# Attention mixings moved into the out projection, residual additions moved up to five halves on

## The diff under test

The two attention mixings stood behind halves 110 (inside the last value chunk) and 113; they now stand behind 112 and 115, both within the out projection's first chunk. The copies of value chunk 3 stand at 113 in place of 112. The additions of out projection chunks 0 to 3 and the squares of their sums stood one half behind each chunk's last half; they now stand 6, 4, 2 and 1 behind it (125, 131, 137, 144 in place of 120, 128, 136, 144), and the turns of chunks 0 to 2 stand at 127, 133, 139 in place of 122, 130, 138. What hangs on `ATT_AT` (copying the mixing into `y`, asking for the residual rows, splitting `y`) moves with it. Nothing else changes.

```diff
--- before.py
+++ after.py
@@ -133,14 +133,16 @@
 HIST_AT = [LEVEL_AT[0] + LEVELS + 1, LEVEL_AT[1] + LEVELS]
 LB_AT = LAST["K", 0] + 10
 REC_AT = [LAST["V", 0] + 2, LAST["V", 1] + 1]
-ATT_AT = [LAST["V", 2] + 1, LAST["V", 3] + 2]
+ATT_AT = [LAST["V", 3] + 1, LAST["V", 3] + 4]
+VALUES_AT = [LAST["V", 0] + 1, LAST["V", 1] + 1, LAST["V", 2] + 1, LAST["V", 3] + 2]
+ADD_AT = [LAST["O", _c] + _after for _c, _after in enumerate((6, 4, 2, 1))]
 assert FIRST["V", 3] == REC_AT[1] + 2
 
 H_SQUARED = [LAST["O", DC - 1] + 4, LAST["D", DC - 1] + 1]
 H_TURN = {}
 for _r, _kind in enumerate("OD"):
     for _c in range(DC):
-        H_TURN[LAST[_kind, _c] + (2 if _c == DC - 1 else (3, 7)[_r])] = (_r, _c)
+        H_TURN[LAST[_kind, _c] + (2 if _c == DC - 1 else (8 - 2 * _c, 7)[_r])] = (_r, _c)
 assert KEYS_AT == sorted(KEYS_AT) and KEYS_AT[-1] <= LAST["F", 0]
 assert LEVEL_AT[0] + LEVELS <= LEVEL_AT[1] and LEVEL_AT[1] + LEVELS <= REC_AT[0]
 
@@ -787,7 +789,7 @@
 
             for n in range(1, HALVES + 5):
                 for c in range(4):
-                    if n == LAST["V", c] + 1:
+                    if n == VALUES_AT[c]:
                         copy_values(c)
                 for i, (kind, _, c) in enumerate(OWN_TURNS):
                     if n == LAST[kind, c] + 1:
@@ -835,7 +837,7 @@
                     act.wait_ge(half_done, LAST["U", 2 * UC - 1] + 1)
                     act.dma_start(gain_row[:], gain_rows).then_inc(row_in, 16)
                 for c in range(DC):
-                    if n == LAST["O", c] + 1:
+                    if n == ADD_AT[c]:
                         square_h(0, c, T)
                     if n == LAST["D", c] + 1:
                         square_h(1, c, OWN)
```

## What the kernel has to compute

```python
# S=512, D=2048, 8 HGRN2 heads and 8 attention heads of 128, D_FF=5632, float32
a = rmsnorm(h, norm_mix)
hq, hf, hi, hg, aq, ak, av = split(a @ w_in)           # 7 parts of 1024 columns
y_hg = hgrn2_mixer(hq, hf, hi, hg, lb, hg_norm)        # gated linear recurrence
y_att = chunk_attention(aq, ak, av, rel_bias)          # softmax over this and 8 earlier chunks of 64
h = h + concatenate([y_hg, y_att]) @ w_out
h = h + conv_ffn(rmsnorm(h, norm_ffn), w_up, conv_w, conv_b, w_down)
h = h + sigmoid(rmsnorm(h, norm_ple) @ w_ple_gate) * (p @ w_ple_proj)
return rmsnorm(h, final_norm)
```

## The kernel as it stood

| | |
|---|---|
| time before, median of 3 | 962.53 us (960.64 to 1054.55) |
| profiled execution, its own time | 960.23 us |
| its span, slowest core (all cores) | 958.4 us (954.5 to 958.4) |
| TensorE busy | 917.6 us, 96% |
| VectorE busy | 673.7 us, 70% |
| ScalarE busy | 584.7 us, 61% |
| HBM read | 239.77 MB, 251 GB/s over the span |

### One profiled run, no edit

How to read it: one execution, slowest core, us unless ns; L and a number is a source line. 1 busy time by engine, 2 the same in 40 slices (tenths; PEclk the granted TensorE clock), 3 DMA queues, 4 the chain that set the end, 5 groups by cost and what they waited for, 6 DMA issues and landing times.

```text
span 958.4 us, 10908 instructions; the slowest of 8 cores (954.5 to 958.4 us)
## 1 busy us (share of the span) xinstructions
PE 917.6 (96%) x4122; PEld 628.8 (66%) x4122; DVE 673.7 (70%) x764; ACT 584.7 (61%) x748; POOL 103.3 (11%) x76
## 2 busy tenths in 40 slices
PE   7999999999999999999999999999999998999985
PEld 6776677777888888888865555555665554444442
DVE  4867656565663433222379899999999998999986
ACT  5754455555222122121367798888888896878875
POOL 0000000000000000000000033343332324000011
PEclk8999999999999999999999999999999998999998
DMA  8995445563222254385499999999999999999992
GB/s 264 315 299 203 178 173 202 194 219 137 83 88 89 88 160 153 129 268 207 146 317 295 337 344 345 332 336 342 345 330 342 343 333 341 343 342 337 337 340 85
DMA packets 35663, 241.02 MB, mean 251 GB/s; under 512 B 4502, under 2 KB 4886, under 8 KB 7446
## 3 DMA queue, kind: packets, MB, share of 16 engines
q1 hardware_dynamic: 35085, 238.95, 73.6%
q10 hardware_dynamic: 525, 1.36, 0.5%
HBM read 239.77 MB, written 0.52 MB: 251 GB/s over the span
## 4 chain that ended last, share of the span: by engine, by line
PE 69%; DVE 12%; DMA 10%; ACT 3%; issue 2%; SPq 1%; POOL 1%; ACTq 0%; DVEq 0%; POOLq 0%
PE bank L1308 10%; PE bank L1310 10%; PE bank L1309 10%; DVE ring_lo L892 9%; DMA ring<-in_weights 9%; PE bank L1294 6%; PE bank L1296 6%; PE bank L1295 6%; PE bank L1256 5%; PE bank L1258 5%; PE bank L1257 5%; ACT w_hi L598 2%; PE bank L1440 1%; DMA h<-in_x_own 1%; PE bank L1323 1%
## 5 line engine op out<-in xcount | busy, mean ns | idle before, releaser
L892 DVE TENSOR_TENSOR ring_lo<-ring,w_hi 128x1024 fp32r<-128x1024 f32 x380 | 466.2, 1265 | 160.7 <-ACT w_hi L598 159.1
L598 ACT ACTIVATE w_hi<-ring 128x1024 fp32r<-128x1024 f32 x380 | 391.6, 1057 | 244.8 <-PE bank L1296 98.5
L1308 PE MATMUL bank<-w_hi,n_hi 128*66 128x512 f32 x352 | 139.4, 396 | 2.5 <-DVE n_lo L1099 2.1
L1309 PE MATMUL bank<-w_hi,n_lo 128*66 128x512 f32 x352 | 138.3, 393 | 0.0
L1310 PE MATMUL bank<-ring_lo,n_hi 128*66 128x512 f32 x292 | 114.8, 393 | 0.0
L565 POOL TENSOR_TENSOR tap<-tap,tap 128x256 f32<-128x256 f32 x22 | 45.4, 2064 | 632.4 <-DVE tap L1109 631.4
L1294 PE MATMUL bank<-w_hi,a_hi 128*128 128x512 f32 x256 | 101.4, 396 | 0.0
L1295 PE MATMUL bank<-w_hi,a_lo 128*128 128x512 f32 x256 | 99.6, 389 | 0.0
L892 DVE TENSOR_TENSOR spare_lo<-spare,w_hi 128x1024 fp32r<-128x1024 f32 x56 | 69.4, 1263 | 34.8 <-ACT w_hi L598 34.6
L1256 PE MATMUL bank<-a_hi,w_hi 128*128 128x512 f32 x224 | 89.7, 401 | 0.4 <-DVE ring_lo L892 0.4
L1323 PE MATMUL bank<-w_hi,f_both 128*128 128x512 f32 x172 | 78.2, 455 | 11.9 <-DVE ring_lo L892 10.5
(11 more groups left out here) (208 smaller groups left out, 1179.3 us busy)
## 6 DMA issues: line engine op xcount, KB each, us to landing
ring<-in_weights SPq DMA_DIRECT2D x192, 1024.0 KB, 12.6
spare<-in_weights SPq DMA_DIRECT2D x27, 1024.0 KB, 13.1
xs<-in_x SPq DMA_DIRECT2D x8, 512.0 KB, 11.5
bias<-in_bias SPq DMA_DIRECT2D x1, 1056.0 KB
ring<-in_weights SPq DMA_DIRECT2D x4, 256.0 KB, 9.1
ring<-in_weights SPq DMA_DIRECT2D x2, 512.0 KB, 10.8
spare<-in_weights SPq DMA_DIRECT2D x2, 512.0 KB, 32.1
h<-in_x_own ACTq DMA_DIRECT2D x1, 528.0 KB
```

Of the source, the lines that this page charges most:

```text
L598: nc.scalar.activation(high_part(n), raw(n), ACT.Copy).then_inc(hi_ready, 1)
L892: nc.vector.tensor_tensor(low_part(n), raw(n), high_part(n).bitcast(F32), ALU.subtract).then_inc(lo_ready, 1)
L1308: nc.tensor.matmul(out, x_hi[:, kt, t0:t1], hi, start=kt == 0, stop=False)
L1309: nc.tensor.matmul(out, x_lo[:, kt, t0:t1], hi, start=False, stop=False)
```

## Timing with the edit

Change in run time: -0.15%.

| | before | after |
|---|---|---|
| median of all runs on the first chip | 962.32 us (20 runs) | 960.09 us (20 runs) |
| ratio, 95% interval | | 0.9985 (0.9978 to 0.9991) |
| profiled execution | 960.23 us | 958.48 us |
| spans of the eight cores | 954.5 to 958.4 us | 953.8 to 956.7 us |

The change makes the kernel faster by 0.15%, some 1.4 us. The prediction had 2.5 us. The medians count every run, also slower ones of up to 1055.82 us in which the cores of a die ran at a lower granted clock, and the ratio leaves those out.

What follows compares the result with a forecast made beforehand. From about 478 us the weight stream was taken to bound the kernel. DMA idle falling 3.5 and 1.5 us, less 2 to 3 us returning, was called net 3 us; from about 961 it predicted 958.5 us, range 955.5 to 962.5.

Steps and rivals of the forecast that it cites:

- the first addition waits for the rows: Out projection: rows land at 494.24 us; VectorE and ScalarE stand before the first residual addition, so weight splitting stands too.
- TensorE's lost 3.0 us: Behind the second mixing: nine halves end at about 494.9 us, TensorE goes on at 497.97; 3.0 us lost.
- the first gap: Weight stream stopped from 474 to 476 us, ring full and TensorE freeing no buffer; DMA idle to fall by 3.5 us.
- the second gap: Weight stream at share 0.71 from 505 to 510 us, from TensorE's late frees; DMA idle to fall by 1.5 us.
- the 3 us that were named beside them: Net DMA idle time saved over both gaps less the dry queue, claimed the same as TensorE's lost wait.
- the mixings' place: Experiments' theory: moving mixings gains nothing; rival: value stage ending 3.5 us earlier and freed buffers give the gain; no chance given.
- a dry queue near 487 us: Weight stream: buffers freed early are filled and the queue runs dry, so about 2 to 3 us of idle come back.
- nothing new is waited for behind the mixings: Between the mixings TensorE has two or three halves against some 2 us of copies and splitting: no new stall, at most 1 us.
- the rows land by 497 us: Residual rows, 11.3 us after the request, land at 497 us at the latest, before the addition near 498: no wait.

## Looking back

### Why the prediction was right in direction and too large

The main cause of the measured gain is that VectorE no longer waits for the residual rows at the first addition of the out projection. Before, they landed too late on four of the eight cores, which waited 2.5 to 2.8 us and reached the last addition 1.6 to 1.9 us late, counted from the first mixing. Moving only the additions, their squares and the turns, with the mixings where they had been, gave the full ratio of 0.9985 (0.9976 to 0.9994). Asking for the rows 3.8 us later in the kernel before made all eight cores wait 3.8 to 6.5 us and the time 0.62% longer (0.38 to 0.86%); in the kernel after nearly the same delay left waits of 1.0 us at most and the ratio at 0.9986 (0.9976 to 0.9996).

Point by point:

- **That the first addition waits for the rows, and TensorE with it: right on the core that was read, not on all.** The page shows the slowest core, one of the four that wait. The spans before average 957.6 us on the four that waited and 955.7 us on the four that didn't; after, all eight average 955.2 us. The time is that of the slowest core, and a core that never waited took 957.7 us before, only 0.7 us less than the slowest; so the gain is less than what a waiting core wins.
- **That TensorE's lost 3.0 us are the price: the term that was mis-sized.** It was taken whole, from the end of nine halves behind the second mixing (494.9 us) to the next matmul in the chain of waits (497.97 us). But TensorE wasn't idle all that time: the chain of waits went through ScalarE and VectorE there and doesn't list what TensorE did beside it. TensorE's own rows on core 1 before (start us, us, what, idle us before it):

```profile
494.45 0.40 PE L1310 MATMUL bank<-ring_lo,y_hi 128*66 128x512 f32 x1
495.00 0.47 PE L1499 MATMUL bank<-ident,h 66*128 66x66 f32 x4 [0.15 <-DVE h L1047]
496.14 0.44 PE L1308 MATMUL bank<-w_hi,y_hi 128*66 128x512 f32 x1 [0.67 <-DVE ring_lo L892]
...
497.35 0.39 PE L1310 MATMUL bank<-ring_lo,y_hi 128*66 128x512 f32 x1
497.97 0.45 PE L1308 MATMUL bank<-w_hi,y_hi 128*66 128x512 f32 x1 [0.23 <-DVE spare_lo L892]
```

  From 496.14 us it did a tenth half, six matmuls or 1.4 us of work, so of the 3.0 us some 1.6 were lost. The stretch from the first mixing to the last addition says the same: 60.4 us on core 1 and 58.8 on core 0, which didn't wait. The wait of VectorE was 2.5 us, and part of it cost nothing, since TensorE went on with the halves that had been split ahead. On a core that doesn't wait TensorE has no gap in this stage: 24 halves of 1.39 us and three turns of 0.22 us are 34.0 us, and from the first addition to the last core 0 took 34.1. A stage that ends 1.6 to 1.9 us earlier, on the waiting cores alone, is near the 1.4 us that were measured.
- **That DMA idle time falls by 3.5 us in the first gap and 1.5 us in the second, less 2 to 3 us near 487 us: the second gap went the other way.** These terms add up to 2 to 3 us, not to the 3 us that were named beside them. Measured as the mean of the eight cores, one execution each (idle time is a window's length less its DMA busy time), the value stage ended 3.5 us earlier as forecast, but DMA idle time fell only from 13.2 to 10.4 us between 455 and 480 us, rose from nothing to 1.1 us between 480 and 500 us, and rose from 2.2 to 3.7 us between 500 and 515 us, where a fall of 1.5 us had been forecast. From 455 to 560 us it is 15.6 us in place of 15.9. That the forecast of 2.5 us came near the measured 1.4 is in part luck: an oversized wait and a second gap of the wrong sign stand in it.
- **That the mixings' place brings nothing by itself: right up to the end of the out projection, not shown for the whole.** Without a wait the stretch is the same but for the 6.9 us of halves that changed sides, and moving the additions alone gave the full ratio. With only the mixings moved the kernel took 958.11 us, ratio 0.999 (0.998 to 1.0), with waits of up to 3.0 us left; this doesn't exclude a small gain of its own.
- **That the buffers freed earlier come back as a dry queue near 487 us: right in kind, wrong in place.** By the records of the weights' packets, mean of the eight cores, 151.4 MB were left to load at 480 us after, against 152.4 before: 1.0 MB ahead, 2.8 us at 338 GB/s. At 520 us it is 140.6 against 140.8. The lead is lost mostly between 500 and 515 us; between 480 and 490 us the DMA idle time grew by only 0.9 us. Early loads fill the ring earlier; then the stream waits for TensorE's frees (after, core 1's load queue waited for TensorE five times between 499 and 516 us, up to 8.2 us), and its lead is gone. By the time at which the weights' packets reach 102 MB, the four cores that had waited are 2.0 us earlier (531.3 in place of 533.3 us) and the other four 0.8 us later (531.4 in place of 530.6).
- **That nothing new is waited for behind the mixings: right.** TensorE's first matmul behind the second mixing starts at its end (480.85 + 3.52 = 484.37 us), and the waits of TensorE from 440 to 545 us hold one entry, 2.1 us before the up projection, which was there before as well.
- **That the rows land by 497 us: too cautious.** They landed at 490.1 to 492.1 us; the additions start at 497.4 to 499.1 us.

Core 0, which waited in neither kernel, shows in its windows what the lead is worth. Before and after (window, busy us by engine, granted clock, DMA share, GB/s):

```profile
455.00:480.00 25.00, 25.00 (x139) 20.98 (x138) 10.72 (x11) 9.96 (x13) 0.00 (x0) 1.00 0.51 187
480.00:490.00 10.00, 10.00 (x51) 6.33 (x51) 6.11 (x7) 6.55 (x9) 0.00 (x0) 1.00 0.98 283
500.00:515.00 15.00, 15.00 (x69) 8.93 (x68) 13.81 (x15) 11.79 (x15) 0.00 (x0) 1.00 0.90 302
```

```profile
455.00:480.00 25.00, 25.00 (x128) 20.07 (x127) 8.98 (x10) 9.00 (x13) 0.00 (x0) 1.00 0.60 214
480.00:490.00 10.00, 10.00 (x62) 7.39 (x60) 7.19 (x9) 6.56 (x10) 0.00 (x0) 1.00 0.90 269
500.00:515.00 15.00, 15.00 (x73) 9.06 (x72) 14.36 (x17) 12.03 (x13) 0.00 (x0) 1.00 0.78 255
```

The DMA share rises from 0.51 to 0.60 in the first window, 2.2 us of 25, and falls from 0.90 to 0.78 in the last, 1.8 us of 15, and from 0.98 to 0.90 in between, 0.8 us of 10. What the first window wins the other two lose, and the spans are 955.7 and 955.1 us.

What stays open is how often the kernel before waits on how many cores: only one of its executions has a trace, and the time of an execution depends on its latest core. Open is also how a lead of 0.6 us at 102 MB, mean of the eight cores, becomes 1.4 us at the last packet of the weights (952.8 in place of 954.2 us): most of the way between them the stream runs full, and a span differs by some us from core to core.

### What to carry to other kernels

Read a wait on every core before pricing it, when the time is that of the slowest: the page's core is the one that has the waits. Before a gap between two entries of a chain of waits is priced, look at what the engine did in it: here 1.4 of 3.0 us were matmuls. Then check the price at the end of the stage, between two fixed events, on a core that waits and on one that doesn't. And where loads wait for a full ring of buffers, ask when the ring is full next: here buffers that came free earlier moved the stream's idle time from one gap to the following one.

### What the runs showed of the hardware that was not expected

The cores of one execution fall into two groups by a small difference in time. Before, core 0 asked for the rows at 481.7 us and the last packet ended at 489.0; core 1 asked at 482.9 and the last packet ended at 493.8. By the DMA records the rows are 66 packets of 8 KB on both. Between the first and the last of them 79 packets of weights ran on core 0, in 4.3 us, and 175 on core 1, in 6.3 us; the other three cores of either group are alike (71 to 103 and 171 to 183). So the rows don't stand behind all weights that were asked for first, they share the DMA engines with them. The Trainium skill, in "DMA: Bandwidth & Descriptors", section "Queues, rings and completion order", says that each DMA engine takes turns between the queues it has work for, a packet at a time. The records agree as far as the packets of the two loads lie among each other; how many each queue gets in a turn they don't show. In these traces the small load on ScalarE's queue is the slower the more weights run beside it, and it landed 2.6 to 4.9 us later on half of the cores. After, with 47 to 85 packets of weights in between, it took 3.7 to 4.8 us from first to last packet on every core.

Behind the longer waits TensorE fell to its lower level. In the kernel before with the rows asked for later, TensorE stood still for 1.4 to 4.1 us before the turn behind the first addition, and the granted clock was 0.50 for 3.4 to 6.9 us from between 496.3 and 499.7 us on; it averaged 0.85 to 0.98 between 500 and 515 us on the eight cores. In the kernel before, where TensorE stood still for 0.7 us at most, no stretch between 480 and 520 us is below 1.00. The Trainium skill, in "TensorE: Matmul & The Clock Gate", section "Part 1: The HAM clock gate (the 'warmup' mystery)", says that the clock takes two values, 1.2 and 2.4 GHz, and falls when TensorE has been idle; the trace has only these two levels too. Part of the 5.9 us of that run is the clock. No run measures its share apart; an estimate from these stretches, at half the rate, is 1.7 to 3.4 us of TensorE's time by the end of the out projection.
